# Starting the output projection of the latent attention between its last heads

## The diff under test

The rows of heads 0 to 7 are normalised, transposed and split while heads 11 to 15 are still under way, through PSUM banks 0 and 2, which these heads have left by then. Units 0 and 1 of `w_o` (the rows of heads 0 to 7) are then multiplied bank by bank: the four parts of banks 0 and 2 stand between the steps 14 to 18 of the heads, and the four parts of banks 1 and 3 behind the last step, when heads 8 to 15 are normalised and transposed. `project` follows with units 2 and 3 only, for tile 0 and then tile 1, on top of the sums begun. The hook that transposes the stream of tile 0 moves from (1, 2), in the middle of the four units of tile 1, to (1, 0), ahead of the two that tile 1 has left. On DVE the last three half-unit splits of `w_o` move behind the heads; ACT splits as before.

```diff
+FREED = (0, 2)
...
@@ -643,17 +645,17 @@
                 act.wait_ge(rstd_ready, stat + 1)
                 return rstd[:, stat:stat + 1]
 
-            def high_banks(count, dst):
+            def high_banks(count, dst, bank=None):
 
                 for i in range(count):
                     act.wait_ge(tb_ready, n["tb"] + 1)
                     d, blocks = dst(i)
-                    act.activation(d, PS[:, 4 + n["tb"] % 4, 0:blocks * P].rearrange("p (b m) -> p b m", m=P),
+                    act.activation(d, PS[:, 4 + n["tb"] % 4 if bank is None else bank, 0:blocks * P].rearrange("p (b m) -> p b m", m=P),
                                    ACT.Copy).then_inc(tb_high, 1)
                     n["tb"] += 1
 
-            def high_half(tile, t, half):
-                high_banks(1, lambda i: (tile[:, 4 * half:4 * half + 4, t * P:(t + 1) * P], 4))
+            def high_half(tile, t, half, bank=None):
+                high_banks(1, lambda i: (tile[:, 4 * half:4 * half + 4, t * P:(t + 1) * P], 4), bank)
 
             def high_halves(tile):
                 for half in range(2):
@@ -1170,8 +1172,13 @@
             attention(mla, [2, 3], False)
             for k in range(6):
                 split_half(e + 9 + k // 2, k % 2)
-                attention(mla, [4 + 2 * k, 5 + 2 * k], False)
-            high_halves(hT_hi)
+                attention(mla, [4 + 2 * k], False)
+                if k == 4:
+                    for t in range(TT):
+                        high_half(hT_hi, t, 0, FREED[t])
+                attention(mla, [5 + 2 * k], False)
+            for t in range(TT):
+                high_half(hT_hi, t, 1)
             boundary(4, squares=False)
             squared_mlp(mlps[1])
             n["used"] = m_end(mlps[1])
@@ -1222,19 +1229,19 @@
                 split(u, some=[half])
                 n["split"] += half
 
-            def low_banks(count, dst):
+            def low_banks(count, dst, bank=None):
 
                 for i in range(count):
                     n["high"] += 1
                     dve.wait_ge(tb_high, n["high"])
                     hi, lo, blocks = dst(i)
-                    dve.tensor_tensor(lo, PS[:, 4 + n["tb"] % 4, 0:blocks * P].rearrange("p (b m) -> p b m", m=P),
+                    dve.tensor_tensor(lo, PS[:, 4 + n["tb"] % 4 if bank is None else bank, 0:blocks * P].rearrange("p (b m) -> p b m", m=P),
                                       hi.bitcast(F32), ALU.subtract).then_inc(tb_free[n["tb"] % 4], 1)
                     n["tb"] += 1
 
-            def low_half(hi, lo, t, half):
+            def low_half(hi, lo, t, half, bank=None):
                 part = (slice(0, P), slice(4 * half, 4 * half + 4), token_cols(t))
-                low_banks(1, lambda i: (hi[part], lo[part], 4))
+                low_banks(1, lambda i: (hi[part], lo[part], 4), bank)
 
             def low_rows(hi, lo, tiles=range(TT)):
                 for t in tiles:
@@ -1417,12 +1424,15 @@
                                   PS[:, 2 * t + half, :].rearrange("p (h d) -> p h d", d=a.dv),
                                   a.sums[:, heads, t:t + 1].to_broadcast([P, a.H // 2, a.dv]), ALU.mult).then_inc(h_ready, 1)
 
-            def out_rows(a):
-
-                for t in range(TT):
-                    low_half(hT_hi, hT_lo, t, 0)
+            def out_rows(a, meanwhile=None):
+
+                if meanwhile is None:
+                    for t in range(TT):
+                        low_half(hT_hi, hT_lo, t, 0)
                 for t in range(TT):
                     normalise_half(a, h, t, 1)
+                if meanwhile:
+                    meanwhile()
                 for t in range(TT):
                     low_half(hT_hi, hT_lo, t, 1)
 
@@ -1815,11 +1825,17 @@
             attention(mla, [0, 1, 2])
             copy_values(1)
             attention(mla, [3, 4], False)
-            for k in range(6):
+            for k in range(3):
                 split_half(e + 9 + k // 2, k % 2)
-                attention(mla, [5 + 2 * k, 6 + 2 * k], False, h)
-            attention(mla, [mla.H + 1], False, h)
-            out_rows(mla)
+                attention(mla, [5 + 2 * k, 6 + 2 * k], False)
+            for t in range(TT):
+                normalise_half(mla, h, t, 0)
+            attention(mla, [11, 12, 13], False)
+            low_half(hT_hi, hT_lo, 0, 0, FREED[0])
+            attention(mla, [14], False)
+            low_half(hT_hi, hT_lo, 1, 0, FREED[1])
+            attention(mla, [15, 16, 17], False)
+            out_rows(mla, lambda: split_half(e + 10, 1))
             boundary(5, 4)
             squared_mlp(mlps[1])
             for t in range(TT):
@@ -1862,7 +1878,7 @@
                 pe.wait_ge(acc_copied, n["copied"])
 
             def project(units, kcs, widths, hi=hT_hi, lo=hT_lo, kc0=0, copies=0, banks=0, rows=None, hooks=None, chunks=None, order=None,
-                        second=None):
+                        second=None, begun=False):
 
 
 
@@ -1881,7 +1897,8 @@
                             tb_done(pe, rows(t, half) if callable(rows) else rows + 2 * t + half)
                             turned_rows.add((t, half))
                     between = {place[2:]: run for place, run in hooks.items() if place[:2] == (t, j)}
-                    place = (n["u"] + j, t, kc, kcs, widths, lambda t, i: PS[:, banks + 2 * t + i, :], j == 0, j == units - 1, hi, lo)
+                    place = (n["u"] + j, t, kc, kcs, widths, lambda t, i: PS[:, banks + 2 * t + i, :], j == 0 and not begun,
+                             j == units - 1, hi, lo)
                     if second and (t, j) == (0, 0):
                         products(*place, fresh=True, banks=[0])
                         second()
@@ -1912,12 +1929,12 @@
                 n["u"] += len(kcs)
                 n["copied"] += copies
 
-            def turn(sources, rows=P):
+            def turn(sources, rows=P, bank=None):
 
                 if n["tb"] >= 4:
                     tb_done(pe, n["tb"] - 4)
                 for i, src in enumerate(sources):
-                    mm = pe.transpose(PS[0:rows, 4 + n["tb"] % 4, i * P:(i + 1) * P], src, ident[:])
+                    mm = pe.transpose(PS[0:rows, 4 + n["tb"] % 4 if bank is None else bank, i * P:(i + 1) * P], src, ident[:])
                 mm.then_inc(tb_ready, 1)
                 n["tb"] += 1
 
@@ -2544,8 +2561,34 @@
             pe.wait_ge(keys_copied, 4)
             attention(mla, range(8, 11))
             pe.wait_ge(values_copied[1], 2)
-            attention(mla, range(11, mla.H + 3), h)
-            out_project(h)
+            attention(mla, [11, 12])
+            first = n["tb"]
+            for t in range(TT):
+                wait_h()
+                turn([h[:, t, P * b:P * (b + 1)] for b in range(4)], bank=FREED[t])
+
+            def out_part(bank, j, t):
+
+                return products(n["u"] + j, t, 2 * j, 2, wide, lambda t, i: PS[:, 2 * t + i, :], j == 0, False, hT_hi, hT_lo,
+                                t == 0 and bank == 0, banks=[bank])
+
+            attention(mla, [13, 14])
+            tb_done(pe, first)
+            out_part(0, 0, 0)
+            attention(mla, [15])
+            tb_done(pe, first + 1)
+            out_part(0, 0, 1)
+            attention(mla, [16])
+            out_part(0, 1, 0)
+            attention(mla, [17])
+            out_part(0, 1, 1)
+            attention(mla, [18])
+            turn_half(h, 512)
+            for j in range(2):
+                out_part(1, j, 0)
+                out_part(1, j, 1).then_inc(w_used, 1)
+            n["u"] += 2
+            project(2, 2, wide, kc0=4, rows=lambda t, half: first + 2 + t, begun=True, hooks={(1, 0): tile0})
             squared_mlp(mlps[1])
```

## The program it belongs to

```python
def _mla_mixer(h, ...):
    ...                                   # q: 16 heads of 96, k: 16 heads of 96, v: 16 heads of 64
    def block(args):
        logits = (einsum('bqhd,bshd->bhqs', qnb, k_nope) + einsum('bqhr,bsr->bhqs', qrb, k_rope)) * scale
        logits = where(causal, logits, -inf)
        p = softmax(logits)
        return einsum('bhqs,bshd->bqhd', p, v).reshape(bsz, Q_BLOCK, C_HEADS * C_V_DIM)
    ...
    return _from_blocks(out) @ w_o        # the output projection, 1024 x 1024

# in the layer around it
x = x + _rms_norm(mix, norm_mix_post[layer])
hn = _rms_norm(x, norm_ffn_pre[layer])
x = x + _rms_norm(_squared_relu_mlp(hn, mlp_w1[layer], mlp_w2[layer]), norm_ffn_post[layer])
```

## The kernel as it stood

| | before |
|---|---|
| time, median of 3 (lowest to highest) | 1034.36 us (1033.71 to 1034.41) |
| the profiled execution: its own time, its span | 1034.64 us, 1032.8 us |
| granted PE clock, share of full | 0.998 |
| busy: PE, PEld, DVE, ACT, POOL | 98%, 83%, 65%, 55%, 7% |
| chain that ended last: PE, ACT, DVE, issue | 92%, 3%, 2%, 2% |

### One profiled run, no edit

How to read it: one execution, slowest core, us unless ns; L and a number is a source line. 1 busy time by engine, 2 the same in 40 slices (tenths; PEclk the granted TensorE clock), 3 DMA queues, 4 the chain that set the end, 5 groups by cost and what they waited for, 6 DMA issues and landing times.

```text
span 1032.8 us, 14270 instructions
## 1 busy us (share of the span) xinstructions
PE 1013.8 (98%) x5164; PEld 852.5 (83%) x5164; DVE 666.6 (65%) x1076; ACT 567.4 (55%) x909; POOL 75.4 (7%) x106
## 2 busy tenths in 40 slices
PE   7999999999999999999999999999999999999997
PEld 6887878888888888787878888888899888888886
DVE  5566566457656555769966776566669858666663
ACT  6468446427545454675554655455467647454551
POOL 1010011001000000210050200000050001000000
PEclk9999999999999999999999999999999999999999
DMA  9746136414554545373433555554256324655521
GB/s 349 295 164 227 43 117 238 170 41 140 206 203 163 203 172 198 132 280 104 186 145 127 213 211 198 194 180 173 84 178 209 123 82 168 240 202 185 181 82 41
DMA packets 28959, 176.81 MB, mean 171 GB/s; under 512 B 3264, under 2 KB 3888, under 8 KB 10480
## 3 DMA queue, kind: packets, MB, share of 16 engines
q1 hardware_dynamic: 26784, 170.08, 45.4%
q0 software_dynamic: 1456, 5.48, 1.5%
q10 hardware_dynamic: 672, 0.62, 0.3%
HBM read 174.62 MB, written 1.05 MB: 170 GB/s over the span
## 4 chain that ended last, share of the span: by engine, by line
PE 92%; ACT 3%; DVE 2%; issue 2%; DMA 1%; POOL 0%; SPq 0%; DVEq 0%; ACTq 0%
PE PS L1851 67%; PE PS L2167 10%; PE PS L2171 5%; PE PS L1920 3%; ACT w_hi L627 1%; PE PS L2023 1%; PE PS L1960 1%; PE PS L1977 1%; DVE w_lo L1203 1%; DMA x<-in_x 1%; ACT work L805 1%; PE PS L2001 1%; PE PS L2412 1%; PE PS L2506 1%; PE PS L2515 1%
## 5 line engine op out<-in xcount | busy, mean ns | idle before, releaser
L1851 PE MATMUL PS<-w_hi,hT 128*128 128x512 f32 (+2 forms) x1296 | 323.8, 390 | 2.2 <-issue 1.5
L1209 DVE SCALAR_TENSOR_TENSOR w_lo<-w_raw,gcol,w_hi 128x512 fp32r<-128x512 f32 (+4 forms) x318 | 260.8, 879 | 94.4 <-ACT w_hi L627 92.7
L627 ACT ACTIVATE w_hi<-w_raw,gcol 128x512 fp32r<-128x512 f32 (+4 forms) x326 | 244.5, 817 | 95.7 <-PE PS L1851 69.0
L1851 PEld LDWEIGHTS PS<-w_hi,hT 128*128 128x128 f32 x1296 | 237.7, 189 | 50.0 <-issue 4.6
L1203 DVE TENSOR_TENSOR w_lo<-w_raw,w_hi 128x1024 fp32r<-128x1024 f32 x118 | 143.7, 1251 | 87.2 <-ACT w_hi L627 86.3
L627 ACT ACTIVATE w_hi<-w_raw 128x1024 fp32r<-128x1024 f32 x118 | 119.5, 1052 | 97.8 <-PE PS L1851 92.6
L1851 PE MATMUL PS<-w_lo,hT 128*128 128x512 f32 (+2 forms) x648 | 172.1, 385 | 0.0
L2167 PE MATMUL PS<-hT,w_hi 128*128 128x512 f32 x448 | 156.5, 398 | 0.0
L1851 PEld LDWEIGHTS PS<-w_lo,hT 128*128 128x128 f32 x648 | 120.9, 188 | 23.8
L2171 PE MATMUL PS<-hT,w_lo 128*128 128x256 f32 x448 | 116.6, 281 | 0.0
L1851 PE MATMUL PS<-w_hi,gT_hi 128*128 128x512 f32 x408 | 114.2, 393 | 0.0
(11 more groups left out here) (198 smaller groups left out, 809.0 us busy)
## 6 DMA issues: line engine op xcount, KB each, us to landing
w_raw<-in_w SPq DMA_DIRECT2D x64, 1024.0 KB, 4.8
w_raw<-in_w_gu SPq DMA_DIRECT2D x22, 1024.0 KB, 4.8
w_raw<-in_w_in SPq DMA_DIRECT2D x11, 1024.0 KB, 7.8
w_raw<-in_w_dn SPq DMA_DIRECT2D x22, 512.0 KB, 4.5
w_raw<-in_w_mem_k SPq DMA_DIRECT2D x4, 1024.0 KB, 4.8
w_raw<-in_w_out SPq DMA_DIRECT2D x4, 1024.0 KB, 4.8
w_raw<-in_w_cq SPq DMA_DIRECT2D x4, 1024.0 KB, 4.8
w_raw<-in_w_mem_v SPq DMA_DIRECT2D x4, 1024.0 KB, 4.8
```

Source lines behind the costliest of these rows:

```text
L627: act.activation(high, source, ACT.Copy, scale=1.0 if col is None else gcol[:, col + TURNED * k:col + TURNED * k + 1])\
L1209: ins = dve.scalar_tensor_tensor(out=lo, in0=raw, scalar=gcol[:, col + TURNED * k:col + TURNED * k + 1], in1=hi, op0=ALU.mult, op1=ALU.sub ...
L1851: mm = pe.matmul(bank(t, j)[:, 0:width], rows[:, kc0 + k, tok], w[:, s, at:at + width], start=begin and i == 0, stop=end and i == 2)
```

## Expected

PE, 98% busy, was taken to bound the kernel, so only its idle time could move. The terms -1.5 + 1.3 + 3.8 + 0.5 = +4.1 us gave 1038.4 us, 8 times in 10 between 1036.6 and 1040.0 us.

## Measured

Change in run time: +0.52%.

| | before | after |
|---|---|---|
| median (lowest to highest) of 6 runs | 1034.38 us (1033.65 to 1035.35) | 1039.91 us (1039.58 to 1040.83) |
| the profiled execution: its own time, its span | 1034.64, 1032.8 us | 1039.62, 1037.8 us |
| mean granted PE clock of the profiled execution | 0.998 | 0.994 |
| busy PE, DVE, ACT | 98%, 65%, 55% | 98%, 64%, 55% |

The changed kernel is slower by 5.53 us: ratio 1.0052, 95% interval 1.0042 to 1.0063.

The account below looks back on a forecast made before the run.

Parts of the forecast that it names:

- the part ahead of the boundary: From the heads' tail to tile 0's last product: -1.5 us gained, +1.3 and +0.5 us lost, +0.3 us together.
- The idle term: At tile 0's transposes, directly behind its last product: PE idle 3.8 us, 3.5 uncovered plus 0.3 for the later second half.
- filled gaps: In the tail of the heads, parts of the projection fill PE's waits between the last steps: -1.5 us.
- the uncovered normalisation: Behind the last head's values, no product covers PE's wait for normalising tile 0 and the rest of tile 1: +1.3 us.
- switching between heads and parts: In the last heads' steps, alternating between heads and projection parts costs an estimated 0.5 us of refilling.
- The way to the other side: Steps 11 to 18: if DVE paces them, three 1.22 us splits moved out give back 3.7 us, time 1034.8 us.

## Afterwards

### Why the prediction was right, and what it had left out

- **Forecast: slower, by 4.1 us to 1038.4, range 1036.6 to 1040.0. Measured: 1039.91 us, 5.53 us slower.** Direction and main cause, the wait that nothing covers, were right. One term, the clock's 2.3 us, was missing, and the part ahead of the boundary was forecast 0.7 us too dear. That the time lies inside the range, by 0.09 us, is partly luck: the clock's 2.3 us added to the forecast make 1040.7 us, outside it.
- **The main cause.** The transposes of tile 0's new stream stand directly behind tile 0's last product, and nothing is put between them for PE to do until the stream has gone through ACT, POOL and DVE. PE idles 3.56 us there, the granted clock falls from 1.00 to 0.50, and the work behind runs slow. Moving these transposes to that place in the kernel before, and nothing else, gave 1040.00 us. Putting 5.44 us of tile 1's products in front of them, with the early start kept, gave 1034.49 us, the time of the kernel before (1034.50 in the same comparison).
- **The idle term: 3.8 us forecast** (3.5 for the first half of the stream, 0.3 for the second). Measured 3.56 us, and the transposes take 1.08 us instead of 0.79 at the full clock, because the second half comes late: 3.85 us in all. Read straight from the rows before, it held.
- **The missing term: the clock.** The prediction took the work behind the wait at its old durations. With matmuls in place of the idle time the transposes took 1.08 instead of 1.62 us and the next unit 2.84 instead of 4.59: 2.29 us in the trace. That run took 1038.14 us, 1.8 us less than the changed kernel, although it does more. How long the clock stays low differs from run to run: 6.8 us in the changed kernel's trace (841.8 to 848.7) and 3.4 us in the kernel before with the moved transposes (839.2 to 842.6). The changed kernel's six runs have mean clocks from 0.993 to 0.998, with times within 1.25 us of each other. The run at 0.998 took 1039.93 us, no less than the others, although a mean that rounds to 0.998 lacks at most 0.25% of 1038 us, which makes 5.2 us at half clock in the whole launch and not the 6.8 us of the trace. So the 2.3 us are shown for the trace and by the run with added matmuls; what the clock costs in each of the other runs stays open.
- **The part ahead of the boundary: +0.3 us forecast** (-1.5 for filled gaps, +1.3 for the uncovered normalisation, and +0.5, for which no row was given, for switching between heads and parts). Measured -0.36. The normalisation cost what was forecast: a gap of 1.07 us, and transposes behind it that take 1.01 us (827.74 to 828.75) instead of 0.80 (826.41 to 827.21 before). Switching did too: the four parts between the steps take 0.46 us more than parts within a run of products. The mis-sized term is the filled gaps: 1.65 us in the heads' tail and the vanished wait of 0.32 us between the two banks, 2.0 us instead of 1.5. The last 0.1 us is spread over the products behind the heads.
- **The way to the other side: steps paced by DVE**, so that the splits moved out of them give time back. The heads' tail did get 1.65 us shorter, but those are its gaps: the wait of 0.62 us, the transposes of heads 0 to 7, which took 1.29 us with waits and now take 0.88, and shorter ones. PE's steps ahead of them had next to no idle time to give (busy 5.00 of 5.00 us from 810 to 815 before).

### What to carry to other kernels

When products are moved forward from behind a dependency, look at what they were covering: here two units of tile 1 hid a boundary of 3.5 us, and pulling as many products into gaps worth 2.0 us uncovered it. Count for each tile what is left to do between its last product and the first instruction that needs its result, and keep tile 1's work for that place. One step further on, the cover also gave DVE time to empty its queue: with only one unit as cover (2.72 us) PE waited 0.67 us at this boundary and 1.54 us at the next, and the kernel took 1037.26 us.

### What the hardware showed

A standstill of PE of 3.55 us brought the clock down in both traces that have one behind the attention, although it had been at 1.00 for some 700 us before. In one it fell 2.1 us into the idle time, in the other 0.4 us after work had begun again (at 839.2, idle from 835.26 to 838.81). So such a wait cost more than its length: 3.56 us of idle drew 2.3 us after it in one trace, and 3.55 us drew 1.4 in the other (0.35 in the transposes, against their 1.08 us at the full clock, and 1.09 in the unit). With matmuls put into the wait the clock stayed at 1.00.

Shorter gaps in the same stage left it at 1.00: 1.07 us behind the last head and, in the run with one unit as cover, 1.54 us. The length of a gap does not decide alone, though. In a stage that the change does not touch, PE has a gap of 1.6 us and, some 1 us behind it, one of 0.4 us (the transposes at 131.02 and 132.06 in the changed kernel's trace). There the clock fell to 0.50 for 3.4 us in the traces of the changed kernel and of all four experiments, and stayed at 1.00 in that of the kernel before, which has the same gaps.
